# A chain of four transformer blocks in float32: evictions, exponentials and divisions of sliding attention reordered, a scan's features in two parts, the last layer norm by halves

### What does this kernel compute?

```python
# sliding-window attention, 16 query heads, 2 key heads, blocks of 128, window 128
s = einsum('bnqkgd,bnskd->bnkgqs', q, kb) * 64 ** -0.5     # banded, masked
mx = maximum(max(s, axis=-1), sink)
e = exp(s - mx)
p = e / (sum(e, axis=-1) + exp(sink - mx))
o = einsum('bnkgqs,bnskd->bnqkgd', p, vb)
return o @ w_out + b_out

# scan mixer: the pool's 512 features and the scan's 1024 enter one product
return concatenate([y_pool, rms_norm_2(y * silu(z), norm_w)], axis=-1) @ w_out

# the last thing computed: x = layer_norm(ALPHA * x + swiglu(x)), over 1024 columns
mu = mean(x); var = mean(square(x - mu))
return (x - mu) * rsqrt(var + LN_EPS) * g + b
```

### Which lines change?

Attention in its first steps: the scores of step 3 are issued ahead of the last bank of the query product; ACT runs the exponentials of step 3 and then evicts q 7 before its other work of step 3; VectorE divides step 2 ahead of its rest of q 6, and evicts q 7 ahead of its copy of step 3. In the sliding attention's first query product, evictions are interleaved with weight splitting. In the other attention the exponentials of step 0 go ahead of the weight splitting. The scan's features are transposed in two parts, one step of the product apart. In the three closes with a pre-norm, feature part 2 goes ahead of the last norm tile on VectorE. One sum of squares in the gate comes a step earlier. The last layer norm treats tile 3 by halves and in PSUM; tile 2 is scaled by ACT and gets its bias from GpSimd; the two last tiles are stored by halves, the last half issued by ACT.

```diff
@@ -663,8 +663,10 @@
                 dve_norm_out(e, w, name, 2)
+            dve_feat(e, w, name, 0, BA, gain, free, [2])
+            if normed:
                 dve_norm_out(e, w, name, 3)
-            dve_feat(e, w, name, 0, BA, gain, free, range(2, 4))
+            dve_feat(e, w, name, 0, BA, gain, free, [3])
         def pool_rms_close(e, w, name, nk, normed):
@@ -728,7 +730,52 @@
                 ve.name("x", name, t, z)
+        def dve_ln_last(e, w, name, b0, b1, g, b_, gtok):
+            banks = (b0[3], b1[3])
+            halves = [slice(512 * z, 512 * z + 512) for z in range(2)]
+            for t in range(NT):
+                for z in (0,):
+                    if t < 3:
+                        dve_ln_put(e, w, name, t, z, b0[t], 1.0)
+                    else:
+                        dve_ln_sum(e, w, name, z, b0[t])
+            for t in range(3):
+                if t == 1:
+                    dve_ln_out(e, w, name, 0, b_)
+                dve_ln_put(e, w, name, t, 1, b1[t], 1.0)
+                dve_ln_var(e, w, name, t)
+                dve_ln_centre(e, w, name, t, g, gtok)
+                if t == 1:
+                    dve_ln_out(e, w, name, 1, b_)
+            dve_ln_sum(e, w, name, 1, b1[3])
+            dve_ln_var(e, w, name, 3)
+            for z in range(2):
+                w.wait_ge(ve, "var", name, 3)
+                p = PS[banks[z]]
+                e.scalar_tensor_tensor(p[:, :], p[:, :], ST[:, 70:71], g[:, halves[z]], ALU.subtract, ALU.mult).then_inc(
+                    ve.sem, ve.tick("centred", name, 3, z))
+            for z in range(2):
+                w.wait_ge(po, "rstd", name, 3)
+                w.wait_ge(ve, "centred", name, 3, z)
+                e.scalar_tensor_tensor(X[:, 3, halves[z]], PS[banks[z]][:, :], ST[:, 79:80], b_[:, halves[z]], ALU.mult,
+                                       ALU.add).then_inc(ve.sem, ve.tick("x", name, 3, z))
+            ve.name("x", name, 3)
+        def dve_ln_sum(e, w, name, z, b):
+            w.wait_ge(mm, "done", f"{name}.{z}", 3)
+            w.wait_ge(ve, "part", name, 3, z)
+            e.scalar_tensor_tensor(PS[b][:, :], X[:, 3, 512 * z:512 * z + 512], 1.0, PS[b][:, :], ALU.mult,
+                                   ALU.add).then_inc(ve.sem, ve.tick("put", name, 3, z))
+            w.wait_ge(ve, "put", name, 3, z)
+            e.bn_stats(bn(3, z), PS[b][:, :]).then_inc(ve.sem, ve.tick("stats", name, 3, z))
         def dve_ln_close(e, w, name, b0, b1, scale, g, b_, gtok, free, last=False):
+            if last:
+                dve_ln_last(e, w, name, b0, b1, g, b_, gtok)
+                return
             for t in range(NT):
@@ -760,11 +807,29 @@
                 act_feat(e, w, name, 0, b1, None, free, [3])
+            else:
+                run(late)
+                w.wait_ge(po, "rstd", name, 2)
+                w.wait_ge(ve, "centred", name, 2)
+                e.activation(X[:, 2, :], X[:, 2, :], ACT.Copy, scale=ST[:, 78:79]).then_inc(
+                    sc.sem, sc.tick("scaled", name))
         def pool_ln_rstd(e, w, name, t):
...
                 po.sem, po.tick("rstd", name, t))
+        def pool_ln_last(e, w, name, nk, b_):
+            run(weight_steps(weight_lo, e, w, name + ".0", nk))
+            run(weight_steps(weight_lo, e, w, name + ".1", nk))
+            for t in range(3):
+                pool_ln_rstd(e, w, name, t)
+            w.wait_ge(sc, "scaled", name)
+            for z in range(2):
+                if z:
+                    pool_ln_rstd(e, w, name, 3)
+                c = slice(512 * z, 512 * z + 512)
+                e.tensor_tensor(X[:, 2, c], X[:, 2, c], b_[:, c], ALU.add).then_inc(po.sem, po.tick("x", name, 2, z))
         def pool_ln_close(e, w, name, nk):
@@ -1230,7 +1298,7 @@
             for kc in weight_steps(weight_hi, e, w, "gla.g0", 7):
-                if kc in (2, 6):
+                if kc in (2, 5):
                     squares(kc // 4)
@@ -1591,7 +1659,7 @@
                         e.activation(A.stats(u, 3), A.stats(u, 3), ACT.Exp).then_inc(sc.sem, sc.tick("sink", name, u))
-        def dve_attention(e, w, A, steps, maxima=True, rest=True):
+        def dve_attention(e, w, A, steps, maxima=True, division=True, rest=True):
             n, name = A.n, A.name
@@ -1615,17 +1683,15 @@
                                         ALU.add).then_inc(ve.sem, ve.tick("sink", name, u))
-                if not rest:
-                    continue
                 v = u - 2
-                if 0 <= v < n and A.copier(v, 1) is ve:
+                if 0 <= v < n and rest and A.copier(v, 1) is ve:
                     o = A.turned(v, 1)
...
                 x = u - 1
-                if 0 <= x < n:
+                if 0 <= x < n and division:
                     sums = A.stats(x, 2)
@@ -1639,7 +1705,7 @@
                 G = A.ends(u - 4)
-                if G is not None:
+                if G is not None and rest:
                     c, ts = slice(G.c, G.c + 4), slice(G.t * P, (G.t + 1) * P)
@@ -1709,9 +1775,11 @@
                     pe_attention(e, w, SWA, held, [2], scores=False)
+                    pe_attention(e, w, SWA, held, [3], rest=False)
             held[BA[2]] = (ve, "swa.q", 6)
             held[BA[3]] = (ve, "swa.q", 7)
-            pe_attention(e, w, SWA, held, range(3, SWA.n))
+            pe_attention(e, w, SWA, held, [3], scores=False)
+            pe_attention(e, w, SWA, held, range(4, SWA.n))
             pe_rms_close(e, w, "swa.out", lambda cg: cols(d["swa_w_out"][0], cg * 512, 512), 8, AHL, SWA.features(), held,
@@ -1732,8 +1800,10 @@
             run(weight_steps(weight_hi, e, w, "swa.q0", 8))
-            q_out(0)
-            run(weight_steps(weight_hi, e, w, "swa.kv", 4))
+            q_out(0, [0, 1])
+            for kc in weight_steps(weight_hi, e, w, "swa.kv", 4):
+                if kc < 2:
+                    q_out(0, [2 + kc])
             w.wait_ge(mm, "done", "swa.kv", 0)
@@ -1750,11 +1820,12 @@
             act_attention(e, w, SWA, [2], exps=False)
+            act_attention(e, w, SWA, [3], rest=False)
+            q_out(1, [3])
+            act_attention(e, w, SWA, [3], exps=False)
             late = weight_steps(weight_hi, e, w, "swa.q1", 8, 4)
-            for u in range(3, SWA.n + 4):
+            for u in range(4, SWA.n + 4):
                 act_attention(e, w, SWA, [u])
-                if u == 3:
-                    q_out(1, [3])
                 if u > 7:
@@ -1785,12 +1856,15 @@
             dve_attention(e, w, SWA, [0, 1])
-            dve_attention(e, w, SWA, [2], rest=False)
+            dve_attention(e, w, SWA, [2], division=False, rest=False)
             q_rest(1, [0])
             dve_attention(e, w, SWA, [2], maxima=False)
-            q_rest(1, [1, 2])
-            dve_attention(e, w, SWA, [3])
+            q_rest(1, [1])
+            dve_attention(e, w, SWA, [3], maxima=False, rest=False)
+            q_rest(1, [2])
+            dve_attention(e, w, SWA, [3], division=False, rest=False)
             q_rest(1, [3])
+            dve_attention(e, w, SWA, [3], maxima=False, division=False)
             dve_attention(e, w, SWA, range(4, SWA.n + 4))
@@ -2041,9 +2115,8 @@
                                   held, BB, BA):
-                if kc == 2:
-                    ssm_feat(1)
-                    ssm_feat(0)
+                if kc in (2, 3):
+                    ssm_feat(3 - kc)
             pe_feat(e, w, "ev.out", x_tile, lambda t: (ve, "x", "ev.out", t), 0, BA, held)
@@ -2169,9 +2242,9 @@
             for kc in act_ln_close(e, w, "ev.out", 12, BA, [(mm, "done", "ev.out.1", 3)]):
-                if kc == 2:
-                    for half in (1, 0):
-                        act_feat(e, w, "ssm", half, eB, V_SN, [(mm, "y", 15)])
+                if kc in (2, 3):
+                    act_feat(e, w, "ssm", 3 - kc, eB, V_SN, [(mm, "y", 15)])
+                if kc == 3:
                     w.wait_ge(ve, "yn", 1)
@@ -2615,8 +2688,10 @@
                                  scale=96.0 ** -0.5).then_inc(sc.sem, sc.tick("nope", m))
+            act_attention(e, w, ODD, [0])
             for kc in weight_steps(weight_hi, e, w, "odd.nope", 2):
-                act_attention(e, w, ODD, [kc])
+                if kc == 0:
+                    act_attention(e, w, ODD, [1])
             nope(0)
@@ -2685,7 +2760,7 @@
             dve_attention(e, w, ODD, range(2))
-            dve_attention(e, w, ODD, [2], rest=False)
+            dve_attention(e, w, ODD, [2], division=False, rest=False)
             nope(1)
@@ -2762,6 +2837,8 @@
                     lambda: gains("ln_ffn1", 1, "odd.out"), True)
+            w.wait_ge(ve, "x", "ffn1", 3, 1)
+            e.dma_start(out[0, 3 * P:4 * P, 512:D], X[:, 3, 512:D]).then_inc(stored.sem, stored.tick(by=16))
         def vector(e, w):
@@ -2802,9 +2879,13 @@
                 weight_in(e, w, i)
-            for t in range(NT):
+            for t in range(2):
                 w.wait_ge(ve, "x", "ffn1", t)
```

(13 more changed lines are left out.)

### Where does the old version spend its time?

How to read it: one execution, slowest core, us unless ns; L and a number is a source line. 1 busy time by engine, 2 the same in 40 slices (tenths; PEclk the granted TensorE clock), 3 DMA queues, 4 the chain that set the end, 5 groups by cost and what they waited for, 6 DMA issues and landing times.

```text
span 2360.2 us, 29175 instructions
## 1 busy us (share of the span) xinstructions
PE 2334.2 (99%) x11493; PEld 1932.7 (82%) x11493; DVE 706.1 (30%) x1172; ACT 933.9 (40%) x1867; POOL 1078.7 (46%) x886
## 2 busy tenths in 40 slices
PE   9999999999999999999999999999999999999998
PEld 7888888888868888888887888888898778888887
DVE  3424320223474210314446331101142564100113
ACT  4525432334574432433546243223233662332331
POOL 5633644443524554444444454444454504544443
PEclk9999999999999999999999999999999999999999
DMA  6321333332303333332320343333333202433332
GB/s 186 87 62 55 116 98 95 98 98 68 99 19 99 107 98 98 92 101 81 100 88 32 99 121 98 98 96 96 98 98 81 77 1 90 125 102 95 98 98 72
DMA packets 156656, 213.73 MB, mean 91 GB/s; under 512 B 33584, under 2 KB 81448, under 8 KB 156520
## 3 DMA queue, kind: packets, MB, share of 16 engines
q1 hardware_dynamic: 153280, 203.51, 28.7%
q10 hardware_dynamic: 3239, 8.36, 1.1%
HBM read 209.18 MB, written 2.10 MB: 90 GB/s over the span
## 4 chain that ended last, share of the span: by engine, by line
PE 94%; DVE 3%; ACT 2%; issue 1%; POOL 0%; DMA 0%; SPq 0%; ACTq 0%; DVEq 0%; POOLq 0%
PE PS L343 44%; PE PS L345 40%; PE PS L1546 1%; PE PS L1524 1%; PE PS L463 1%; PE PS L2442 1%; PE PS L2429 0%; DVE SM L1604 0%; ACT WH L307 0%; PE PS L2033 0%; DVE AL L498 0%; ACT s_S L1587 0%; PE PS L1083 0%; PE PS L444 0%; PE PS L2433 0%
## 5 line engine op out<-in xcount | busy, mean ns | idle before, releaser
L318 POOL TENSOR_TENSOR WL<-WS,WH 128x512 fp32r<-128x512 f32 (+2 forms) x764 | 978.0, 1290 | 1067.8 <-ACT WH L307 1046.5
L307 ACT ACTIVATE WH<-WS 128x512 fp32r<-128x512 f32 (+2 forms) x766 | 473.2, 625 | 1175.8 <-PE PS L343 590.2
L343 PE MATMUL PS<-AH,WH 128*128 128x512 f32 (+1 forms) x1776 | 598.2, 369 | 2.8 <-ACT AH L480 1.7
L343 PE MATMUL PS<-AL,WH 128*128 128x512 f32 (+1 forms) x1776 | 594.2, 367 | 1.5 <-DVE AL L498 1.3
L343 PE MATMUL PS<-AH,WL 128*128 128x512 f32 x1584 | 587.3, 390 | 0.0
L343 PEld LDWEIGHTS PS<-AH,WH 128*128 128x128 f32 x1776 | 309.6, 189 | 59.4 <-issue 2.8
L343 PEld LDWEIGHTS PS<-AL,WH 128*128 128x128 f32 x1776 | 309.9, 189 | 57.0 <-DVE AL L498 2.2
L343 PEld LDWEIGHTS PS<-AH,WL 128*128 128x128 f32 x1584 | 297.0, 188 | 61.4
L345 PE MATMUL PS<-WH,h_HH 128*128 128x512 f32 x864 | 336.4, 389 | 0.0
L345 PE MATMUL PS<-WH,h_HL 128*128 128x512 f32 x864 | 336.4, 389 | 0.0
L345 PE MATMUL PS<-WL,h_HH 128*128 128x512 f32 x864 | 336.4, 389 | 0.0
(11 more groups left out here) (356 smaller groups left out, 1895.6 us busy)
## 6 DMA issues: line engine op xcount, KB each, us to landing
WS<-in_mlp_w_up_dram SPq DMA_DIRECT2D x128, 256.0 KB, 2.8
WS<-in_mlp_w_down_dram SPq DMA_DIRECT2D x128, 256.0 KB, 2.7
WS<-in_ffn_w_gate_dram SPq DMA_DIRECT2D x176, 128.0 KB, 2.1
WS<-in_ffn_w_up_dram SPq DMA_DIRECT2D x176, 128.0 KB, 2.2
WS<-in_ffn_w_down_dram SPq DMA_DIRECT2D x88, 256.0 KB, 2.6
WS<-in_gla_w_in_dram SPq DMA_DIRECT2D x48, 256.0 KB, 2.7
WS<-in_even_w_in_dram SPq DMA_DIRECT2D x48, 256.0 KB, 2.6
WS<-in_odd_w_in_dram SPq DMA_DIRECT2D x32, 256.0 KB, 2.6
```

The source lines that it names most:

```text
L307: e.activation(WH[:, s, 0:n], WS[:, s, 0:n], ACT.Copy).then_inc(hi.sem, hi.tick(i))
L318: e.tensor_tensor(WL[:, s, 0:n], WS[:, s, 0:n], WH[:, s, 0:n].bitcast(F32), ALU.subtract).then_inc(lo.sem, lo.tick(i))
L343: return e.matmul(PS[b][0:mw, cs], weight[:, s, m * mw:(m + 1) * mw], x[:, cs], start=start, stop=stop, skip_group_check=head is not None)
```

### How fast was the old version?

| | |
|---|---|
| time, median of 3 | 2360.25 us (2360.2 to 2364.85) |
| the profiled execution's own time | 2361.98 us |
| its span | 2360.2 us, granted clock 0.998 |
| busy: PE, PEld | 2334.2 us (99%), 1932.7 us (82%) |
| busy: VectorE, ACT, GpSimd | 706.1, 933.9, 1078.7 us |
| chain that ended last | PE 94%, VectorE 3%, ACT 2%, issue 1% |
| DMA | 213.73 MB, mean 91 GB/s |

### What was predicted before the run?

TensorE, busy for 99% of the span, was taken to bound the kernel. Sliding attention 3.0, scan's features 1.2, other attention 0.8, end 1.0, less 0.2, sum to 5.8 us: 2354.5 us, between 2351.5 and 2359.0.

### Faster or slower?

Run time stayed within half a per cent, down by 0.37%.

The changed kernel takes 2352.17 us (median of 5 runs, 2352.04 to 2353.87); the kernel before, run beside it, 2361.8 us (5 runs, 2360.2 to 2364.85). The ratio is 0.9963, 95% interval 0.9951 to 0.9974. The forecast was 2354.5 us, between 2351.5 and 2359.0.

A forecast was written before the change was run, and what follows sets the result against it.

The forecast's parts named there:

- The sliding attention: Largest gap of TensorE, ahead of the values: 1.71 us of wait and about 1.6 us of slow clock; 3.0 us gained.
- that covers the wait, so the clock should hold: Sliding attention: scores of step 3 asked for 2.76 us earlier cover TensorE's 1.71 us wait, keeping the clock at 1.00.
- The norm closes and the gate give nothing I can count, 0.2 us lost: Norm closes and gate: no countable gain, entered in the sum as 0.2 us lost.
- The scan's features: TensorE's 0.67 us wait and slower second sixteen transposes (3.00 us against 1.91): evictions catch up between two parts, 1.2 us gained.
- The other attention: TensorE waits 1.0 us for an exponential behind a conversion and a table load; exponentials first gain 0.8 us.
- The end: Behind the last variance: one of VectorE's three full-width operations moves to ACT and GpSimd, smaller store 0.3 us quicker; 1.0 us gained.
- The power of GpSimd that I feared for: At the end: GpSimd must fit the last power between its additions; no size of its own given.
- The way to the slower side: Later attention: steps pile up on busy VectorE, split features come 1.5 us late, 2361.5 us; slower had chance 0.03.

### Why was the prediction right, and where it was not?

The kernel became faster because TensorE, which is busy for 99% of the span, stands still for less time in eight places (0.7 to 1.3 us each, 7.2 us in all) and because one operation of 1.2 us left VectorE at the end (0.9 us). Every kernel here has two times some 1.6 us apart; by the lower ones the gain is 8.1 us, from 2360.25 to 2352.13 us. The forecast said 5.8, and 2354.5 us. That the sum came so near is in part luck: it had 1.8 us too much for the sliding attention and 3.9 us too little for places that it counted as nothing or left out.

**The sliding attention, forecast 3.0 us: it gave 1.2.** The forecast summed a wait of TensorE (1.71 us, for the last query eviction) and 1.6 us of work lost in four us behind it at a granted clock of 0.61. With the new order of the attention alone in the kernel before, the lower time fell from 2360.25 to 2359.09 us. The step "that covers the wait, so the clock should hold" failed in both halves. The wait was not covered but shortened to 1.10 us, as VectorE's copy of the turned scores (0.70 us) now stands behind the eviction; a wait of 0.48 us at the transposes just ahead, for a divided score, is gone; the two make 1.1 us. The scores were asked for 2.76 us earlier, but the exponentials came only 1.96 us earlier, as VectorE evicts another query part ahead of the maxima. And the clock gave nothing that shows in the times: with the gap filled by seven matmuls that nobody reads the kernel had the same lower time as before (2360.28 against 2360.25 us) and the same upper one (2361.87 against 2361.86). The slow stretch that the forecast read in its one trace goes with the upper time, and it comes where the gap is shortened as well: at 1284 us in the kernel with two orders of ACT put back, at 1776 us in the one with the scan, the other attention and the end put back.

**"The norm closes and the gate give nothing I can count, 0.2 us lost": they gave 2.8 us, and the first query evictions, which the forecast left out, 0.9.** This is the main part that the forecast missed and the largest part of the gain. With the order of the three closes alone put back (feature part 2 behind the last norm tile on VectorE) the changed kernel took 2354.19 us instead of 2352.13, lower times: 2.06 us for three sites. In each, the low part of feature 2 waited on VectorE behind a norm tile, and TensorE waited 0.43 us for it and started eight matmuls 0.59 us later. With two orders of ACT put back, the sum of squares in the gate and the first query evictions, the gaps at the gate (0.52 us, worth 0.77) and at the key product (0.55 us, worth 0.92) were back; that kernel ran once, and the sizes are read from its trace. The failure was one of reading: the list of waits of the kernel before has all of them (1.3 us in three waits at the closes, 0.5 at the gate, 0.6 at the key product), and I weighed only single waits of 0.67 us and more. A gap cost more than its entry (0.77 for 0.52, 0.92 for 0.55): the entry leaves out the tail of the last matmul, and the first matmuls behind a gap stand further apart (0.34 us instead of 0.23 at the key product).

**The scan's features, forecast 1.2 us, gave 1.32**, and for the reason given, that the evictions catch up: with twelve matmuls between the two parts the second sixteen transposes took 1.91 us instead of 3.00, and the wait of 0.67 us ahead was gone. Their consumer then waits 0.38 us for a weight, which is in the 1.32. **The other attention, forecast 0.8 us, gave 1.11**: the first exponential starts at once behind the copies, the table load is done while TensorE is busy, and TensorE's wait of 1.00 us for it is gone. The load itself took 1.28 us in both kernels. The Trainium skill, "ScalarE activation tables: per-element evaluation and per-set limits", section "What a function is on this engine", puts two functions of different sets one table load (1283 ns) apart; the trace agrees, and what the change saves is not the load but its place on the path. **The end, forecast 1.0 us, gave 0.92**, but otherwise composed: VectorE's end behind the last variance came 1.0 us earlier (2.77 us instead of 3.77), where 0.74 was forecast, and from there to the end of the span, the last store, it took 3.14 us instead of 3.06, where 0.3 us were to be saved by storing halves. The power of GpSimd that I feared for ran between its two additions in 0.55 us. With all three put back together, the lower time rose from 2352.13 to 2355.63 us, 3.5 us, which bears out the three readings of the trace (3.35).

**The way to the slower side**, a pile-up of work on VectorE in the later attention, did not come: VectorE is busy 18.35 of 20 us there, before 18.39, and the 1.2 us gained ahead of it are kept to the end.

The terms isolated on the chip sum up: 1.16 (attention) + 2.06 (closes) + 3.5 (scan, other attention, end) by lower times, and 1.62 (gate and key product) by the trace, are 8.3 us, against 8.1 measured. The three of the last group were put back together, and their single sizes are read from the traces.

### What carries over to other kernels?

Where one engine is busy for 99% of the span, add up all entries of its list of waits, the small ones too, and ask of each line of the diff which entry it touches: here waits of 0.4 to 1.7 us in seven lines of that list made up 7 of the 8 us, and the one line that moves a feature ahead of a norm tile was worth more than the largest gap. Before a stretch at a lower granted clock is entered in a sum as a price of the gap ahead of it, look whether the times fall into groups; here two traces from different groups lie 9.9 us apart, and the change gave 8.1. And when an order is moved so that a wait ends earlier, look at what now stands behind the thing that was waited for.

### What did the runs show of the hardware?

TensorE's granted clock fell to 0.50 (1.2 of 2.4 GHz) once, for three to four us, in each of the four traced executions with the upper time, and in none of the four with the lower. In one of them TensorE was busy and had waited for nobody in the 36 us ahead; in one its longest wait in the 30 us ahead was 0.25 us; in the two of the kernel before it had just waited 1.71 us. Matmuls of 512 columns then stand 0.43 us apart instead of 0.23. The stretch costs some 1.6 us there, the distance of the two times; no kernel was traced at both. The Trainium skill, "TensorE: Matmul & The Clock Gate", section "What's actually happening", has the clock in two states, 1.2 and 2.4 GHz, and none between; the trace agrees, as windows inside the stretch read 0.50. What sets it off was not settled: a wait of 2.02 us near the start had none behind it, and filling the gap of the kernel before did not make the upper time rarer (7 of 10 runs above the lower time, 22 of 42 before).

GpSimd's power of one column took 1.52 us at the end of the kernel before and 0.55 us at the same place in the changed one, though VectorE was at work beside it in both. The earlier powers at the end of the kernel before, also beside a full-width operation of VectorE, took 0.55 us each; what makes the long one long is open.
